# Projections between the key tiles of causal attention: whole groups of eight products in place of halves of four

**Trace summary.** One profiled execution on the slowest core, in us unless ns is written; L12 is line 12 of the kernel. 1 busy time (PEld: TensorE's weight loads), 2 busy tenths in 40 slices (PEclk: granted clock), 3 DMA queues, 4 the chain that ended last, 5 costly groups with the idle time before them and its releaser, 6 DMA issues.

```text
span 1967.2 us, 28612 instructions; the slowest of 8 cores (1956.7 to 1967.2 us)
## 1 busy us (share of the span) xinstructions
PE 1747.8 (89%) x10464; PEld 867.1 (44%) x10464; DVE 924.7 (47%) x1878; ACT 654.8 (33%) x1029; POOL 222.1 (11%) x208
## 2 busy tenths in 40 slices
PE   0888788987887898988669999999999999999998
PEld 0445344444443444444334444444444444444443
DVE  1146375654547675655561432516234262533515
ACT  0445246666643556656411111111111111111110
POOL 2123011111011111122220000100000010000001
PEclk9989889999999999999879999999999999999999
DMA  9997411101111211039298110302112030110201
GB/s 164 195 161 80 92 43 65 65 22 65 65 44 65 75 55 65 33 79 127 74 200 165 58 71 12 118 0 85 44 44 86 11 111 8 65 65 11 97 1 64
DMA packets 89052, 145.21 MB, mean 74 GB/s; under 512 B 22099, under 2 KB 59219, under 8 KB 88918
## 3 DMA queue, kind: packets, MB, share of 16 engines
q1 hardware_dynamic: 31670, 106.16, 15.8%
q0 software_dynamic: 57248, 37.23, 15.1%
HBM read 147.04 MB, written 33.55 MB: 92 GB/s over the span
## 4 chain that ended last, share of the span: by engine, by line
PE 70%; DVE 10%; DMA 7%; issue 6%; ACT 4%; POOL 2%; SPq 1%; DVEq 0%; ACTq 0%; POOLq 0%
PE pair L620 16%; PE pair L625 15%; PE bank L637 15%; PE bank L544 4%; PE pair L447 4%; ACT P L754 3%; PE pair L522 3%; DMA kT<-ada_w 3%; PE pair L490 3%; PE bank L447 2%; DMA w_in_sb<-w_in 2%; PE bank L490 2%; DMA xbuf<-x 1%; PE bank L585 1%; DVE small L901 1%
## 5 line engine op out<-in xcount | busy, mean ns | idle before, releaser
L754 ACT ACTIVATE P<-pair 128x1024 bf16<-128x1024 f32 (+1 forms) x320 | 285.4, 897 | 233.4 <-PE pair L527 142.6
L620 PE MATMUL pair<-h2T,wg_sb 128*128 128x512 bf16 x1408 | 334.3, 380 | 5.8 <-DVE ytmp L888 5.8
L625 PE MATMUL pair<-h2T,wu_sb 128*128 128x512 bf16 x1408 | 333.3, 380 | 0.0
L1082 DVE TENSOR_TENSOR gT<-pair,sg 128x512 bf16<-128x512 f32 x176 | 121.0, 691 | 441.3 <-PE pair L625 441.3
L637 PE MATMUL bank<-wd_sb,gT 128*128 128x512 bf16 x1408 | 308.6, 379 | 0.0
L811 ACT ACTIVATE sg<-pair 128x512 f32<-128x512 f32 x176 | 105.1, 597 | 558.6 <-PE pair L620 558.6
L620 PEld LDWEIGHTS pair<-h2T,wg_sb 128*128 128x128 bf16 x1408 | 138.0, 98 | 173.1 <-issue 7.9
L625 PEld LDWEIGHTS pair<-h2T,wu_sb 128*128 128x128 bf16 x1408 | 138.0, 98 | 167.0 <-issue 1.6
L637 PEld LDWEIGHTS bank<-wd_sb,gT 128*128 128x128 bf16 x1408 | 137.8, 98 | 159.8
L544 PE MATMUL bank<-V,P 128*128 128x129 bf16 x2176 | 184.4, 226 | 10.0 <-ACT P L754 9.2
L447 PE MATMUL pair<-w_in_sb,hT 128*128 128x512 bf16 x672 | 166.2, 384 | 23.4 <-DVE rtmp L938 16.5
(11 more groups left out here) (156 smaller groups left out, 1766.4 us busy)
## 6 DMA issues: line engine op xcount, KB each, us to landing
xbuf<-x SPq DMA_DIRECT2D x64, 512.0 KB, 6.6
y<-xbuf SPq DMA_DIRECT2D x32, 512.0 KB, 2.7
xt<-y SPq DMA_DIRECT2D x32, 512.0 KB, 4.6
xr<-y SPq DMA_DIRECT2D x32, 512.0 KB, 3.6
y<-xr SPq DMA_DIRECT2D x32, 512.0 KB, 2.6
wg_sb<-w_gate POOLq DMA_DIRECT2D x11, 512.0 KB, 17.4
wu_sb<-w_up POOLq DMA_DIRECT2D x11, 512.0 KB, 20.3
wd_sb<-w_down POOLq DMA_DIRECT2D x11, 512.0 KB, 38.4
```

Source lines behind the costliest of these rows:

```text
L620: mm = pe.matmul(banks[bg][:, :], wg[f // 2][:, kc, (f % 2) * 128:(f % 2 + 1) * 128], h2T[:, kc, :], start=(kc == 0), stop=(kc == 7))
L625: mm = pe.matmul(banks[bu][:, :], wu[f // 2][:, kc, (f % 2) * 128:(f % 2 + 1) * 128], h2T[:, kc, :], start=(kc == 0), stop=(kc == 7))
L754: a = act.activation(out=Pt[n % 3][:, :, q0:512], in_=pairs[pair_of(gb, kt)][:, :, q0:512], func=AF.Exp, scale=0.125)
L1082: i = v.tensor_tensor(out=gT[:, f, :], in0=banks[2 * (f % 2) + 1][:, :], in1=sg[f % 2][:], op=ALU.mult)
```

**Old kernel.**

| | before |
|---|---|
| time, median of 3 runs | 1964.99 us (1963.39 to 1965.95) |
| profiled execution, its own time | 1968.21 us |
| span in the trace, slowest core | 1967.2 us (cores 1956.7 to 1967.2 us) |
| TensorE matmul busy | 1747.8 us (89%) |
| VectorE busy | 924.7 us (47%) |
| ScalarE busy | 654.8 us (33%) |
| GpSimd busy | 222.1 us (11%) |
| granted TensorE clock, mean of a core | 0.968 to 0.972 of full speed |

**Computes.**

```python
h = x * (1.0 + scale1) + shift1
proj = h @ w_in[l]                       # 1024 -> 2560: q, k, v, u, s
attn_out = _diff_attention(q, k, v, ...) # 4 heads, two softmaxes each, causal
sgu_out = _spatial_gating(gelu(u, s), ...)
mix = concatenate([attn_out, sgu_out]) @ w_o[l]
x = _layernorm(ALPHA * x + gate1 * mix, ln1_g[l], ln1_b[l])
h2 = x * (1.0 + scale2) + shift2
x = _layernorm(ALPHA * x + gate2 * _swiglu(h2, w_gate, w_up, w_down), ...)
```

**Change tried.** When a first part of a q, k, v or wo group is handed out between key tiles, the second part is handed out right behind it and its cost is counted as spent. The same products are made, in the same order among the projections. Groups between blocks and ahead of block 0 stood together before.

```diff
                 while work and spent + work[0][1] / 2 <= total * passed / whole:
                     out += [work[0][0]]
                     spent += work.pop(0)[1]
+                    if out[-1][0] in ("q", "k", "v", "wo") and out[-1][-1] == 0:
+                        out += [work[0][0]]
+                        spent += work.pop(0)[1]
                 if h > 0 and kt == 0:
                     out += [("finA", gb, h - 1)]
```

**Predicted.** TensorE was taken to set the pace, losing 0.71 us per pair that empties a tile. Block terms of 38 us, less 5 us of VectorE waits, gave about 33 us more: 1998 us, range 1984 to 2010 us.

**After the run.** Run time went up by 1.6%.

The kernel with whole groups takes 1997.59 us (median of 5 runs), the kernel before 1963.68 us (median of 5 runs). The ratio is 1.0162, with a 95% interval of 1.0147 to 1.0178: it is slower, by about 32 us by the ratio and 34 us by the medians. 1998 us was forecast. One of the five runs with whole groups took 2193.17 us, with one die at a clock of about 0.87; the ratio goes by the other four.

What follows compares the result with a forecast made beforehand.

Steps and rivals of the forecast that it cites:

- the waits for the exponential would grow by about 33 us: TensorE's waits for ScalarE's exponential, 48.5 us in 61 gaps before, should grow by about as much as the kernel, 33 us.
- 10 us each for blocks 2 and 6, 15 new empty tiles at 0.65 us: Blocks 2 and 6: 20 pairs of half groups on 48 tiles, about 15 newly emptying a tile at 0.65 us, 10 us each.
- 7 us for block 3: Block 3: 12 pairs of half groups on 64 tiles, 10 of them emptying a tile at 0.7 us, 7 us slower.
- 4 us each for blocks 1 and 5, nothing for 0 and 4: Blocks 1 and 5: 20 pairs on 32 tiles, most staying filled, 4 us each; blocks 0 and 4 are crowded, no loss.
- 3 us more for block 7: Block 7, with two pairs of score banks: 8 pairs of half groups at 0.4 us, 3 us slower.
- 5 us less of waits for VectorE, as tiles stretch: TensorE's waits for VectorE where tiles empty should shrink a little as the tiles stretch, taking 5 us off the loss.
- The way to the other side, empty tiles that only use up waits that were there before: Bank releases and VectorE also delayed half groups; emptied tiles cost nothing new; time within 2 us of 1963 us, chance 0.04.

**Why the prediction was right, and where it missed.**

The main cause is that TensorE waits for the exponential in tiles that whole groups leave empty. In blocks 0 to 6 a full key tile takes 1.60 us with nothing behind its values, 1.75 us with a half group and 2.61 us with a whole one, so whole and empty cost 4.21 us where half and half cost 3.50 us. The waits for the exponential ahead of the scores grew from 48.5 us in 61 gaps to 74.1 us in 99 gaps, on the slowest core of each. Blocks 0 to 6 together grew by 41.3 us (median of the cores), and these waits are 25.8 us of it; TensorE's waits for VectorE in them hardly moved (36.0 to 37.4 us). Most of the rest goes with 30 us more at the lower of TensorE's two clock levels (1.2 GHz against 2.4): 12 to 15 us, an estimate, at 0.4 to 0.5 us for each, as worked out below. With an exponential of 128 columns in place of all, an empty tile took 0.88 us, the waits grew by 3.3 us only, and the rise of blocks 0 to 6 was 10.4 us in place of 41.3 us, or in place of 26 to 29 us once the clock's part is taken off; the whole kernel was then 1930.8 us with whole groups and 1934.6 us with halves. The measured times were 1997.59 us for 1963.68 us; the forecast said 1998 us. It also said that the waits for the exponential would grow by about 33 us; they grew by 25.6 us.

The forecast went by terms, and they fared as follows.

- **10 us each for blocks 2 and 6, 15 new empty tiles at 0.65 us.** The traces show 13 more empty tiles in each (16 for 3) and 11.4 and 10.1 us. At the clock of before it is 8 us (102.8 us for 94.8 on a core that had 0.98 in both kernels), and the rest came with a lower clock. The mechanism was right; the count was a little high.
- **7 us for block 3.** With whole groups in block 3 alone the waits rose by 7.2 us, as forecast, but the kernel took about 11 us more (ratio 1.0055), and with whole groups everywhere block 3 rose by 13.1 us. The prediction had no term for the clock: with whole groups everywhere block 3 had 20.5 us at the lower level, with whole groups in it alone 10.2 us, and 3.4 us before. With the gaps partly filled by useless products and again 3.4 us at the lower level, three cores took 117.9 us for it, 7.2 us over before: at the same clock the forecast term is met.
- **4 us each for blocks 1 and 5, nothing for 0 and 4.** They rose by 1.1, 1.3, 2.1 and 2.2 us: 6.7 us for 8.
- **3 us more for block 7.** The wrong sign. That step priced only TensorE's wait for ScalarE. Block 7 has one bank for all projections and transposes, and with half groups three transposes and three wo groups waited 7.1 us for VectorE to empty it. With whole groups these waits were gone, and with two pairs of score banks the waits for the exponential grew by 2.3 us only. With whole groups in block 7 alone the kernel was faster than before, about 1957 us (ratio 0.9952, 0.9926 to 0.9977): 6 us in the block, 4 us behind it, where the last head's transpose waited 8.9 us in place of 12.4 us.
- **5 us less of waits for VectorE, as tiles stretch.** This did not happen where the forecast put it. In blocks 0 to 6 these waits came to 37.4 us for 36.0 (median of the cores); they shrank in block 7 (1.7 us for 8.2) and behind it (16.9 for 19.5), for the reason just told. At the transposes of finished heads in the other blocks they grew: 9.0 us in 5 waits on the pair banks, 1.5 us in one before.
- **The way to the other side, empty tiles that only use up waits that were there before.** It held in block 7. In blocks 2, 3 and 6 it failed by 7 to 8 us each at the clock of before; blocks 0, 1, 4 and 5 lost 1.1 to 2.2 us.

So the total was met partly because two misses, the clock left out and the gain in and behind block 7 taken as a loss, offset each other. What the clock costs was read from blocks 2 and 6, which have one plan. In the kernel with whole groups they took 102.8 us on cores with 3.4 us at the lower level and 107.6 us on cores with 13.7 us: 4.8 us for 10.3, or 0.47. With useless products in the gaps they took 102.1 us at a granted clock of 1.00 and 107.5 us at 0.94 on one core. The Trainium skill, "TensorE: Matmul & The Clock Gate" (Terms), puts the penalty at the throttled time times the share of pulses that is held back, which is half at 1.2 GHz. Here the block at 0.94 spent 13.7 us at the lower level and was 5.4 us longer, 0.39 of it; 0.39 and 0.47 are both somewhat less than by that rule. Over the whole kernel a core spent 132 us at the lower level with whole groups and 110 us before. The 22 us more, at 0.39 to 0.47, are about 10 of the 34 us. That last number is an estimate.

What lowers the clock in those blocks is shown in part. The same page ("A second HAM failure mode: psum-queue depth-cycling") tells of short idle times between groups of matmuls that make the clock swing. The traces fit it: in the kernel with whole groups, core 5, block 2, the clock fell at 338.7 us, behind waits of 0.75, 0.44 and 0.99 us that began at 330.9, 335.2 and 337.5 us. Useless products in the empty tiles brought block 3 from 20.5 to 5.1 us at the lower level (median of the cores). Blocks 2 and 6 still had up to 13.7 us, with the wait of 0.99 us at the turn from one head to the next left as it was. Waits of another kind come ahead of a fall too. With the short exponential and half groups block 3 had 0.92, with 3.3 us of waits for the exponential; there the clock fell behind waits for VectorE of 3.1, 2.4 and 1.6 us. Each of these was read in one execution of its kernel, and why the cores of one execution differ in blocks 2 and 6 stays open. The time with the useless products, 1996 us (ratio 1.0065 to 1.0205), settles nothing.

**What to carry to other kernels.**

Filler work between waits should be cut to the size of the wait: a piece of four products lengthened a tile only from 1.60 to 1.75 us, and the same work in pieces of twice that size left every second gap empty and cost 0.71 us for each pair of tiles. Gaps may also cost a second time, through TensorE's clock: here about 10 of 34 us (an estimate). Price it by the start-to-start time of a tile with none, one and two pieces, and count the tiles that become empty. Where many users share one PSUM bank, look first for waits on its eviction: there the coarser grain, finished away from the other users, can win, so the grain is best chosen block by block.

**What the runs showed of the hardware.**

The granted TensorE clock differed between cores and between blocks of the same plan in one execution: with whole groups block 6 had 0.98 on one core and 0.94 on another, and took 102.8 and 107.4 us. In block 3 it was 0.98 with half groups and 0.92 with whole groups. It was also 0.92 with half groups and a short exponential, where TensorE waited only 3.3 us for the exponential, but fell behind single waits for VectorE of 1.6 to 3.1 us. A block of about 105 us moved by 5.4 us through the clock, more than half of what the change itself cost there. A single block's time should be compared only with the clock beside it.
